# Leaving masked block pairs out of the value products of a hybrid attention layer

## The chip, the cores and the metric

The kernel runs on one core of one Trainium2 chip. The metric is device microseconds (us) from start to end of one launch. Three runs of the kernel before gave 876.66, 875.55 and 874.41 us; their median, 875.55 us, is the time before.

## The reference, cut to what matters

One decoder layer handles a prompt of 1,024 tokens and eight samples of eight tokens. After a modulated norm and one wide input projection, the columns split into a Mamba-2 group (convolution, chunked scan) and a sparse-attention group of 8 query heads of 64, which share 2 key/value heads (four query heads each). Both groups are normed, concatenated, projected back, scaled and added to the input.

The change touches the attention of the prompt. For each block of 128 queries there are three branches. The compressed one attends to means of 32 keys. The selected one gathers the top 16 blocks of 64 keys; a prompt of 1,024 has exactly 16, so it is plain causal attention. The window one masks with

```
dist = q_pos[:, None] - kw_pos[None, :]
mw = ((dist >= 0) & (dist <= WINDOW) & (kw_pos[None, :] >= 0))[None, :, None, None, :]
pw = masked_softmax(sw, mw)
o_w = jnp.einsum('bqkgl,blkd->bqkgd', pw.astype(q.dtype), kv_w[:, :, 1])
```

with WINDOW = 512. A masked pair of query and key has a probability of zero, so it adds nothing to the output, which is a product of probabilities and values.

## The kernel before, in words

All work is written out by hand for each engine inside `build_layer`, with semaphores between engines. The first part (projections, scan, the sample group) is not touched. The second part, from about 545 us to the end, is one list of steps, the string `ORDER` with 523 letters. Every engine walks through the same list in the same order (`for (what, u), again in zip(STEPS, AGAIN)`) and does its own share of each step; steps in which an engine has no share are passed over. Nothing is planned at run time: an engine stops only where a step waits on a semaphore.

The prompt's queries are cut into eight tiles `i` of 128. For each tile and branch, `S` (TensorE, line 2617) makes scores, `SOFTMAX` (VectorE's maximum on line 1984, ScalarE's exponentials on line 1431) turns them into probabilities `PROB`, `TURNP` (VectorE, line 2000) transposes these in place in squares of 32x32, `PV` (TensorE, line 2641) multiplies by the values, `COPY` (ScalarE, line 1438) takes the result out of PSUM into `OT`, and `BACK` (TensorE, line 2651) turns it back. `CV` (line 2626) is the compressed branch's value product. `OUT` (line 2584) is the output projection of tiles that are ready, and TURN/YTURN (line 2555) turn its operands. OUT steps are mixed in between the attention steps.

`PV` has a number `u` from 0 to 15: even is the selected branch and odd the window branch of tile `u // 2`. It has `VALUE_TILES[u]` steps, one per tile of 128 keys: 1 to 8 for the selected branch (36 in all), and 1, 2, 3, 4, 5, 5, 5, 5 for the window branch (30). That makes 66 `v` letters in `ORDER`.

Since `TURNP` transposes only inside 32x32 squares, one PV step works on 16 pairs (b, j): key block b of 32 keys and query block j of 32 queries. For each pair and each of the two key/value heads there is one matmul, in 32-bit floats:

```
for b in range(4):
    for j in range(4):
        q, c = slice(32 * j, 32 * j + 32), again * P + 32 * b
        for kv in range(KVH):
            ins = nc.tensor.matmul(bank(4 + j, 0, P)[HALF[kv]]..., VREP[k, a + again][q, ...], PROB[k][q, ..., c:c + 32],
                                   start=(again == 0 and b == 0), stop=(last and b == 3))
```

Query block j sits in partitions 32j to 32j+31, so it uses the j-th group of 32 rows of TensorE's array and writes PSUM bank 4+j; the key/value head picks one of two halves of 64 columns. The array is thus used as eight tiles of 32 rows by 64 columns, one for each (j, kv). In a step each of the eight tiles gets four matmuls, one per key block b, and a step has 32 matmuls. The first step of a `u` waits for TURNP's transposes, for the values and for the COPY of the `u` before (its four banks); the last matmul of its last step raises `s_values`, for which COPY waits.

One 32-bit matmul stands in the trace as two matmul records (PE), each with a weight load (PEld) of its own.

Of the kernel before, what the change touches and what calls it, by code (L numbers as in the profile page):

```python
# [49 lines left out]
WIN = 512  # L50
# [6 lines left out]
P = 128  # L57
# [79 lines left out]
def build_layer(nc, A, O, where, ncols, gate_dram, out_dram, y_dram, v_dram):  # L137
    ctx = ExitStack()
    with ctx:
# [447 lines left out]
        imp, least, cand, last, drop = (st[:, 110:126], st[:, 126:127], st[:, 128:142], st[:, 142:143], st[:, 144:160])  # L587
# [154 lines left out]
        VALUE_TILES = [min(u // 2, WIN // P if u % 2 else TT) + 1 for u in range(2 * TT)]  # L742
# [21 lines left out]
        def out_part(u, again):  # L764

            return again // 4, again % 4


        LATE = {("YTURN", 7, 0): 0, ("TURN", 7, 0): 1, ("OUT", 7, 0): 0, ("OUT", 7, 1): 1,
                ("BACK", 14, 0): 2, ("YTURN", 8, 0): 3, ("OUT", 8, 0): 2, ("OUT", 8, 1): 3}  # L770
# [7 lines left out]
        for n, ((what, u), again) in enumerate(zip(STEPS, AGAIN)):  # L778
# [26 lines left out]
            for *use, emptied_at, signal in uses:  # L805
# [5 lines left out]
                if use in LATE:  # L811
                    b = LATE[use]
# [1209 lines left out]
        def _(pe):  # L2022
# [143 lines left out]
            for i in range(TT):  # L2166
                j = i % 4
# [376 lines left out]
            for (what, u), again in zip(STEPS, AGAIN):  # L2544
                if what in ("GATE", "YSCALE", "SCALE", "RES", "SQUARE", "ROOT", "FINAL", "SUM", "COPY", "SOFTMAX", "TURNP", "CT", "WGATE", "SAMPLE"):
                    continue
                tile = MIX[u] if what in OUTPUT else None
                r = rows(tile) if what in OUTPUT else None
                if what in ("YTURN", "TURN"):
                    pe.wait_ge(s_scaled, SCALED["SCALE" if what == "TURN" else "YSCALE", u])  # L2550
                    for part in ((what,) if u in APART else ("YTURN", "TURN")):
                        bank_free(part, u, 0)
                        M = Yt(tile) if part == "YTURN" else Q3[:, tile, :]
                        for c in range(4):
                            ins = nc.tensor.transpose(use_bank(part, u, 0)[:, c * r:(c + 1) * r], M[0:r, c * P:(c + 1) * P], ident[0:r, 0:r])
                        ins.then_inc(s_fill, 1)
                    continue
                if what == "OUT" and u == 0:
                    if again == 0:
                        pe.wait_ge(s_wo_in, 16)  # L2560
                        pe.wait_ge(wload[0], 16 * WLOADS[0] + 16)
                        pe.wait_ge(*EMPTY["YTURN", u, 0])
                        bank_free("OUT", 0, 0)
                    if again == 4:
                        pe.wait_ge(*EMPTY["TURN", u, 0])
                    k = again
                    for half in range(2):
                        ins = nc.tensor.matmul(use_bank("OUT", 0, 0)[SR * half:SR * half + SR], mixT(tile, k // 4)[:, k % 4 * r:(k % 4 + 1) * r],
                                               wo[:, k, half * 512:(half + 1) * 512], start=(k == 0), stop=(k == KT8 - 1))
                    if k == KT8 - 1:  # L2570
                        ins.then_inc(s_out, 2)
                    continue
                if what == "OUT":
                    half, n = out_part(u, again)
                    if again == 0:
                        pe.wait_ge(*EMPTY["YTURN", u, 0])
                    if half == 0 and n == 2:
                        pe.wait_ge(*EMPTY["TURN", u, 0])
                    if u == 1 and half == 0:
                        pe.wait_ge(s_wo_scaled, 2 * n + 2)  # L2580
                    if n == 0:
                        bank_free("OUT", u, half)
                    for k in range(2 * n, 2 * n + 2):
                        ins = nc.tensor.matmul(use_bank("OUT", u, half)[0:r], mixT(tile, k // 4)[:, k % 4 * r:(k % 4 + 1) * r], wo[:, k, half * 512:(half + 1) * 512],  # L2584
                                               start=(k == 0), stop=(k == KT8 - 1))
                    if n == 3:
                        ins.then_inc(s_out, 1)
                    continue
                if what == "QT":
                    if u:  # L2590
                        bank_free("QT", u, 0)
                        queries_turned(u)
                elif what == "S":
                    i, k, h, nh = UNITS[u]
                    a, n, step = keys(u)
                    if k == "c":
                        pe.wait_ge(*EMPTY["QT", i, 0])
                    if nh == 1:
                        pe.wait_ge(s_swapped, 6)
                    if u >= 2:  # L2600
                        pe.wait_ge(s_exp, u - 1)
                    base = u % 2 * 1024
                    if k == "c":
                        for g in range(GQ):
                            for kv, q in enumerate(HALF):
                                at = base + kv * 512 + g * NCB
                                ins = nc.tensor.matmul(PS[:, at:at + NCB], QD[i % 2][q, kv * GQ + g, :], KcT[q, 0:NCB], start=True, stop=True)
                        ins.then_inc(s_scores, 1)
                        continue
                    if nh > 2:  # L2610
                        for x in range(2):
                            o = PS[:, base + x * 512:base + x * 512 + nh // 2 * step].rearrange("p (h s) -> p h s", s=step)
                            nc.tensor.matmul(o, identb, masks[:, 3 * P - step:].unsqueeze(1).broadcast_to([P, nh // 2, step]), start=True, stop=False)
                    for x, pair in enumerate(zip(*score_parts(u))):
                        for half, (hh, lo, m, c) in enumerate(pair):
                            stop = nh <= 2 or x == nh // 2 - 1
                            ins = nc.tensor.matmul(PS[:, base + c:base + c + m], QD[i % 2][HALF[half], hh, :], keys_on(half, k, i, hh // GQ, lo, m),  # L2617
                                                   start=nh <= 2, stop=stop)
                    ins.then_inc(s_scores, 1)
                elif what == "CV":  # L2620
                    pe.wait_ge(s_pturned, TURNED["CT", u])
                    bank_free("CV", u, 0)
                    for h in range(AH):
                        for j in range(4):
                            q, a = slice(32 * j, 32 * j + 32), h // GQ * 256 + j * HD
                            ins = nc.tensor.matmul(use_bank("CV", u, 0)[q, h * HD:(h + 1) * HD], C[q, 32 * h:32 * h + 32], Vbd[q, a:a + HD],
                                                   start=True, stop=True)
                    ins.then_inc(s_cv, 1)
                elif what == "PV":
                    i, k = u // 2, "sw"[u % 2]  # L2630
                    a = max(0, i - WIN // P) if k == "w" else 0
                    if again == 0:
                        pe.wait_ge(s_pturned, TURNED["TURNP", LAST_TURN[i, k]])
                        pe.wait_ge(*VALUES_IN[k, i])
                        bank_free("PV", u, 0)
                    last = again == VALUE_TILES[u] - 1
                    for b in range(4):
                        for j in range(4):
                            q, c = slice(32 * j, 32 * j + 32), again * P + 32 * b
                            for kv in range(KVH):  # L2640
                                ins = nc.tensor.matmul(bank(4 + j, 0, P)[HALF[kv]].rearrange("p (g q) -> p g q", g=GQ),
                                                       VREP[k, a + again][q, b * P + kv * HD:b * P + kv * HD + HD],
                                                       PROB[k][q, kv * GQ:kv * GQ + GQ, c:c + 32],
                                                       start=(again == 0 and b == 0), stop=(last and b == 3))
                    if last:
                        ins.then_inc(s_values, 1)
                elif what == "BACK":
                    pe.wait_ge(s_copied, u + 1)
                    bank_free("BACK", u, 0)
                    for g in range(GQ):  # L2650
                        ins = nc.tensor.transpose(use_bank("BACK", u, 0)[:, g * P:(g + 1) * P], OT[:, g * P:(g + 1) * P], ident)
                    ins.then_inc(s_fill, 1)
# [136 lines left out]
```

## Time and profile before

| | |
|---|---|
| median of three runs | 875.55 us (874.41 to 876.66) |
| the profiled execution's own time | 879.68 us |
| its span, first to last instruction | 877.9 us |
| TensorE busy | 825.9 us, 94% of the span |
| VectorE, ScalarE, GpSimd busy | 60%, 41%, 30% |
| mean granted TensorE clock | 0.99 of full speed |

In the rows further down, PE is TensorE's matmuls, PEld its weight loads, DVE VectorE, ACT ScalarE, POOL GpSimd and SP SyncE. L2641 is line 2641 of the kernel. An `xN` counts records; `[a <-who]` at the end of a timeline row says that the engine was idle for a us before the row, and what released it. "issue" means that nothing in the profile was waited for.

### The profile page before, as it was taken

How to read it: one execution, taken by the hardware profiler on the slowest of the kernel's cores; microseconds unless marked ns; L12 is line 12 of the kernel's file. 1: busy time of each engine (PE TensorE's matmuls, PEld its weight loads, DVE VectorE, ACT ScalarE, POOL GpSimd, SP SyncE). 2: the span in 40 equal slices, each digit the busy share in tenths (PEclk: the TensorE clock that was granted, in tenths of full speed). 3: DMA queues.
4: the chain of work that ended last, by engine and by line, in shares of the span. 5: the costliest groups of instructions: out<-in, count | busy, mean ns of one | idle time of the engine just before them, and what ended most of it. 6: DMA issues, size and time to landing. Idle time of an engine off the chain costs nothing. (4 is left out here: it accounts for less than half of the span.)

```text
span 877.9 us, 20074 instructions
## 1 busy us (share of the span) xinstructions
PE 825.9 (94%) x8505; PEld 539.6 (61%) x8505; DVE 530.6 (60%) x1095; ACT 358.5 (41%) x739; POOL 260.4 (30%) x216
## 2 busy tenths in 40 slices
PE   3999999999999999998999998788998999999997
PEld 2447998877788756657555455544556564655563
DVE  2146652376788744457435446878877777766632
ACT  4041002011222245547224237765666656454623
POOL 2048879350000043226311010437301230301121
PEclk9999999999999999999999999899999999999999
DMA  9953265454020000301942451900011011012102
GB/s 303 344 193 103 62 211 209 197 192 161 32 74 1 25 5 1 97 1 42 371 159 70 148 173 26 291 21 28 25 37 63 2 28 49 27 51 74 61 4 96
DMA packets 45410, 89.04 MB, mean 101 GB/s; under 512 B 4388, under 2 KB 26076, under 8 KB 43210
## 3 DMA queue, kind: packets, MB, share of 16 engines
q1 hardware_dynamic: 38202, 54.94, 19.6%
q0 software_dynamic: 6080, 31.79, 10.3%
q8 instruction: 67, 1.10, 0.5%
q10 hardware_dynamic: 1040, 1.05, 0.4%
q14 instruction: 21, 0.17, 0.1%
HBM read 75.49 MB, written 16.40 MB: 105 GB/s over the span
## 5 line engine op out<-in xcount | busy, mean ns | idle before, releaser
L2198 PE MATMUL PS<-W,hT 128*128 128x512 f32 x256 | 113.0, 594 | 0.0
L1984 DVE CUSTOM_DVE_ANT_0 PS<-PS,consts 128x640 f32<-128x640 f32 (+5 forms) x96 | 77.4, 835 | 31.5 <-PE PS L2617 31.3
L2198 PEld LDWEIGHTS PS<-W,hT 128*128 128x128 f32 x256 | 47.9, 190 | 55.7 <-issue 54.8
L1103 POOL TENSOR_TENSOR Q<-Q,U 128x512 f32<-128x512 f32 x16 | 20.3, 1266 | 171.5 <-DVE U L2018 146.6
L1431 ACT ACTIVATE hT<-PS,small 128x128 f32<-128x128 f32 (+7 forms) x64 | 46.9, 741 | 50.2 <-DVE small L1984 49.1
L2584 PE MATMUL PS<-U,Y 128*128 128x512 f32 x128 | 60.1, 602 | 0.0
L2584 PE MATMUL PS<-U,Q 128*128 128x512 f32 x128 | 59.1, 598 | 0.0
L1431 ACT ACTIVATE T<-PS,small 128x640 f32<-128x640 f32 (+4 forms) x64 | 41.8, 666 | 26.5 <-DVE small L1984 25.5
L2000 DVE STREAM_TRANSPOSE hT<-hT 128x1024 f32<-128x1024 f32 (+6 forms) x29 | 42.8, 1488 | 2.0 <-ACT hT L1431 1.9
L2617 PE MATMUL PS<-KTsw,W 64*128 64x512 f32 (+3 forms) x128 | 40.4, 534 | 1.6 <-ACT KcTs L1423 1.2
L2584 PEld LDWEIGHTS PS<-U,Q 128*128 128x128 f32 x128 | 23.5, 190 | 29.0 <-issue 28.9
L2584 PEld LDWEIGHTS PS<-U,Y 128*128 128x128 f32 x128 | 22.7, 190 | 26.3 <-issue 25.2
L1628 DVE SCALAR_TENSOR_TENSOR U<-T,small,U 128x512 f32<-128x512 f32 x48 | 36.1, 752 | 1.7
L2617 PE MATMUL PS<-KTsw,T 64*128 64x320 f32 (+3 forms) x128 | 36.2, 478 | 0.4 <-ACT T L1431 0.4
L2000 DVE STREAM_TRANSPOSE T<-T 128x1280 f32<-128x1280 f32 (+3 forms) x29 | 36.2, 1266 | 0.1
L1131 POOL TENSOR_TENSOR W<-W 128x1024 f32<-128x1024 f32 (+1 forms) x8 | 18.8, 2353 | 48.8 <-ACT W L1416 27.2
L2093 PE MATMUL PS<-T,hT 128*128 128x512 f32 x64 | 31.3, 633 | 1.2 <-DVE hT L1466 1.2
L2153 PE MATMUL PS<-W,U 128*128 128x144 f32 (+1 forms) x192 | 32.1, 317 | 0.0
L1559 DVE TENSOR_TENSOR Q<-PS,Q 128x256 f32<-128x256 f32 x28 | 11.5, 423 | 32.3 <-PE PS L2153 31.9
L2247 PE MATMUL PS<-hT,W 128*128 128x256 f32 x128 | 30.5, 382 | 0.0
L2153 PEld LDWEIGHTS PS<-W,U 128*128 128x128 f32 x192 | 28.4, 190 | 1.7
L2153 PE MATMUL PS<-W,hT 128*128 128x144 f32 (+1 forms) x160 | 27.7, 325 | 0.0
(545 smaller groups left out, 1850.2 us busy)
## 6 DMA issues: line engine op xcount, KB each, us to landing
W<-in_w_in SPq DMA_DIRECT2D x4, 2048.0 KB, 7.9
W<-in_w_ada SPq DMA_DIRECT2D x7, 1024.0 KB, 13.5
U<-in_x_prompt SPq DMA_DIRECT2D x8, 512.0 KB, 11.2
W<-in_w_ada SPq DMA_DIRECT2D x2, 2048.0 KB, 8.6
U<-in_state_win_kv POOLq DMA_DIRECT2D x8, 512.0 KB, 5.4
W<-in_x_prompt SPq DMA_DIRECT2D x8, 512.0 KB, 3.4
out_y_prompt<-W SPq DMA_DIRECT2D x8, 512.0 KB, 3.0
out_new_win_sample<-in_state_win_kv POOLq DMA_DIRECT2D x1, 4032.0 KB, 24.3
```

The source lines that it names most:

```text
L1103: nc.gpsimd.tensor_tensor(Q3[:, i, :], Q3[:, i, :], spare, ALU.add).then_inc(s_added, 1)
L1131: nc.gpsimd.tensor_tensor(x, x, fin_g[0:rows(MIX[u])].rearrange("p (h c) -> p h c", h=2), ALU.mult).then_inc(s_added, 1)
L1431: ins = act.activation(PROB[k][:, hh, 0:n * P], S[:, m, :], ACT.Exp, bias=sneg_m[u % 2][:, m:m + 1], scale=-1.0, accum_out=dsum[i % 2][:, ...
L1628: ins = nc.vector.scalar_tensor_tensor(o, r[:, k:k + 512], w, o, ALU.mult, ALU.add)
L1984: ins = nc.vector.tensor_tensor_reduce(x, x, strip(u), 1.0, -NEG, ALU.add, ALU.min, sneg_m[u % 2][:, m:m + 1])
L2000: ins = nc.vector.transpose(x, x)
L2093: ins = nc.tensor.matmul(bank(i), hT3[:, k, i * P:(i + 1) * P], Wkv[:, k, :], start=(k == 0), stop=(k == KT8 - 1))
L2153: ins = nc.tensor.matmul(slot(n, m), left, right, start=(k == 0), stop=(k == 3))
L2198: ins = nc.tensor.matmul(bank(z_bank(u)), hT3[:, k, i * P:(i + 1) * P], w, start=(k == 0), stop=(k == KT8 - 1))
L2247: ins = nc.tensor.matmul(out, left[:, h], right, start=(k == 0 and m in (1, 2, 7)), stop=(k == 3), skip_group_check=m in (3, 4, 5, 6))
L2584: ins = nc.tensor.matmul(use_bank("OUT", u, half)[0:r], mixT(tile, k // 4)[:, k % 4 * r:(k % 4 + 1) * r], wo[:, k, half * 512:(half + 1) * ...
L2617: ins = nc.tensor.matmul(PS[:, base + c:base + c + m], QD[i % 2][HALF[half], hh, :], keys_on(half, k, i, hh // GQ, lo, m), start=nh <= 2, ...
```

## The change

A function `key_blocks(u, again, j)` names the range of key blocks that query block j needs, and PV passes over the other pairs. In the last tile of every `u`, the one on the diagonal, query block j keeps key blocks 0 to j. In the first tile of a window `u` with i of 4 or more, which is the far edge of the window, it keeps blocks j to 3. All other tiles keep all 16 pairs. The flags that start and stop an accumulation move to the first and last block that is kept. `ORDER`, all waits and all other steps stay.

```diff
+        def key_blocks(u, again, j):
+
+            if again == VALUE_TILES[u] - 1:
+                return 0, j + 1
+            if u % 2 and u // 2 >= WIN // P and again == 0:
+                return j, 4
+            return 0, 4
+
...
                     for b in range(4):
                         for j in range(4):
+                            lo, hi = key_blocks(u, again, j)
+                            if not lo <= b < hi:
+                                continue
                             q, c = slice(32 * j, 32 * j + 32), again * P + 32 * b
                             for kv in range(KVH):
                                 ins = nc.tensor.matmul(bank(4 + j, 0, P)[HALF[kv]].rearrange("p (g q) -> p g q", g=GQ),
                                                        VREP[k, a + again][q, b * P + kv * HD:b * P + kv * HD + HD],
                                                        PROB[k][q, kv * GQ:kv * GQ + GQ, c:c + 32],
-                                                       start=(again == 0 and b == 0), stop=(last and b == 3))
+                                                       start=(again == 0 and b == lo), stop=(last and b == hi - 1))
                     if last:
                         ins.then_inc(s_values, 1)
```

## Rows read from the trace of the kernel before

**Rows 1.** The page's busy time by engine, over the whole span.

```profile
PE 825.9 (94%) x8505; PEld 539.6 (61%) x8505; DVE 530.6 (60%) x1095; ACT 358.5 (41%) x739; POOL 260.4 (30%) x216
```

**Rows 2.** Busy time by engine (count) in stretches of the step list, granted clock, DMA share.

```profile
600.00:660.00 60.00, 56.33 (x710) 29.22 (x702) 50.13 (x91) 39.57 (x90) 17.90 (x10) 1.00 0.11 32
660.00:720.00 60.00, 56.79 (x1328) 36.36 (x1326) 45.86 (x88) 35.77 (x77) 9.63 (x9) 0.97 0.10 32
```

**Rows 3.** Records of the value products' line: count, ns min/median/max, first and last start.

```profile
L2641 PE MATMUL PS<-hT,Y x1024: 264/268/319, 599.0 to 838.5; 32*64 32x128 f32 x171
...
L2641 PE MATMUL PS<-hT,Vs x960: 264/268/471, 549.8 to 826.2; 32*64 32x128 f32 x192
...
L2641 PE MATMUL PS<-T,Vw x960: 264/268/319, 558.6 to 849.0; 32*64 32x128 f32 x192
...
L2641 PE MATMUL PS<-T,Y x960: 264/268/468, 626.0 to 849.9; 32*64 32x128 f32 x192
...
L2641 PE MATMUL PS<-hT,hst x192: 267/268/319, 728.3 to 836.7; 32*64 32x128 f32 x192
...
L2641 PE MATMUL PS<-hT,cmpm x128: 267/268/318, 774.3 to 837.7; 32*64 32x128 f32 x128
```

**Rows 4.** TensorE's waits from 545 us on: total us, times, longest.

```profile
PE PS L2641 <- issue: 8.1, 9, 1.6
PE PS L2651 <- ACT OTb L1438: 2.5, 3, 0.9
PE PS L2626 <- issue: 2.3, 1, 2.3
```

**Rows 5.** TensorE's timeline, bursts on 8, 8, 1, 2, 4 tiles; last CV's durations (ns).

```profile
709.01 2.10 PE L2641 MATMUL PS<-T,Y 32*64 32x128 f32 x128
...
712.34 1.21 PE L2641 MATMUL PS<-T,Y 32*64 32x128 f32 x64
...
653.73 0.60 PE L2463 MATMUL PS<-consts,Q 128*128 128x128 f32 x4
...
449.61 1.09 PE L2529 MATMUL PS<-U,T 128*64 128x128 f32 x16
...
692.71 1.10 PE L2626 MATMUL PS<-Vbd,KcTs 32*32 32x64 f32 x64
...
L2626 PE MATMUL PS<-Vbd,KcTs x512: 211/214/239, 546.1 to 804.6; 32*32 32x64 f32 x171
```

**Rows 6.** Timeline of TensorE: bursts broken by a wait for nothing shown.

```profile
574.75 1.09 PE L2626 MATMUL PS<-Vbd,KcTs 32*32 32x64 f32 x63 [2.31 <-issue]
...
598.70 0.48 PE L2641 MATMUL PS<-hT,Vs 32*64 32x128 f32 x17 [1.51 <-issue]
...
664.07 0.69 PE L2641 MATMUL PS<-T,Vw 32*64 32x128 f32 x30 [1.63 <-issue]
...
726.41 0.91 PE L2641 MATMUL PS<-hT,Y 32*64 32x128 f32 x39 [1.24 <-issue]
...
770.79 0.99 PE L2641 MATMUL PS<-hT,Y 32*64 32x128 f32 x48 [1.36 <-issue]
...
829.18 1.74 PE L2641 MATMUL PS<-hT,Y 32*64 32x128 f32 x99 [0.52 <-issue]
```

**Rows 7.** Busy time by engine (count) between one such break and a later one.

```profile
598.69:664.06 65.37, 60.07 (x883) 32.10 (x883) 54.10 (x99) 42.51 (x95) 19.21 (x11) 1.00 0.12 34
664.06:726.40 62.34, 59.52 (x1387) 37.84 (x1386) 45.24 (x88) 36.67 (x80) 13.21 (x11) 0.97 0.09 28
726.40:770.78 44.38, 42.48 (x883) 24.79 (x883) 35.61 (x58) 25.93 (x51) 8.26 (x8) 1.00 0.11 38
770.78:829.17 58.39, 57.79 (x881) 30.62 (x881) 39.34 (x66) 33.02 (x61) 8.25 (x8) 1.00 0.20 64
```

**Rows 8.** The DMA queue that carries instructions: packets, MB, share of 16 engines.

```profile
q8 instruction: 67, 1.10, 0.5%
```

**Rows 9.** Granted clock (third number from the right end, before DMA share) after the break at 664 us.

```profile
664.00:667.00 3.00, 2.93 (x45) 0.65 0.46 180
```

**Rows 10.** Timeline of TensorE right behind that break, and the same score unit's start elsewhere.

```profile
664.69 0.72 PE L2617 MATMUL PS<-KTx,T 64*128 64x320 f32 x1
...
666.96 3.04 PE L2641 MATMUL PS<-T,Y 32*64 32x128 f32 x128
...
711.04 0.53 PE L2617 MATMUL PS<-KTsw,W 64*128 64x320 f32 x1
```

## The prediction

> **What bounds the kernel now.** I read first the busy time by engine: TensorE is busy for 825.9 of the 877.9 us of the span, 94%, and VectorE, the next, for 60% [rows 1]. The reader is to see that only TensorE's time counts, unless the change makes it so much faster that another engine comes up. In the stretch of the value products this holds too: in the 60 us from 600 TensorE works 56.33 and VectorE 50.13 us [rows 2]. What TensorE waits for there comes second. The longest item is "issue", a wait for nothing that the profile shows: 8.1 us in nine waits ahead of value products and 2.3 us ahead of one CV; the largest wait for another engine, on COPY, is 2.5 us [rows 4].
>
> Third, the value products themselves. Their records add up to 1024 + 3 x 960 + 192 + 128 = 4,224 [rows 3], which is 66 steps of 64. So a step of 32 matmuls has 64 records and as many weight loads.
>
> Fourth, and this decides, what one step costs. A burst of one step takes 1.21 us, and one of two steps 2.10 us [rows 5]; a record on its own lasts 0.27 us (median 268 ns) [rows 3]. In the long burst the starts are thus (2.10 - 0.27) / 127 = 0.0144 us apart. This can be read in two ways: each record costs TensorE 14.4 ns, and fewer records cost less; or each of the eight tiles of the array takes its own records one after the other, every 8 x 0.0144 = 0.115 us, all eight at once. Bursts of the same 128 columns on fewer tiles tell which. On one tile four records take 0.60 us: (0.60 - 0.27) / 3 = 0.110 us a record. On two tiles sixteen take 1.09 us: (1.09 - 0.27) / 15 = 0.055, and 0.109 for each tile. CV has half the columns (64) on four tiles: its record lasts 0.21 us, (1.10 - 0.21) / 63 = 0.0141, and 0.057 for each tile, half as much [rows 5]. One, two, four and eight tiles all give the same 0.11 us for 128 columns of one tile. So a tile's own chain sets the time, and a step lasts as long as its longest chain.
>
> **The change, part by part.** It removes matmuls and adds nothing: no wait, no DMA, no work on another engine; no step moves. In 20 of the 66 steps, 16 on the diagonal and 4 on the window's edge, 6 of 16 pairs go: 12 of 32 matmuls, 24 records and 24 weight loads a step. Over all that is 480 of 4,224 records and as many loads.
>
> *The chains.* On the diagonal query block 0 keeps one key block, block 1 two, block 2 three and block 3 all four. The two tiles of block 3 still do 4 matmuls, or 8 records: 8 x 0.11 = 0.88 us, what they did before. On the edge the same holds for block 0. The work that is taken out lay beside the longest chain in every shortened step, so its first-order worth is nothing. Could tiles that are done early start the next step? A whole step gives block 3's tiles four matmuls again, so their chain only runs on. An edge step could make up for a diagonal one where the two touch, but between them stands the COPY of the first, for which the second's banks wait.
>
> *The tail of a burst.* By tile pace the burst of one step should take 0.27 + 7 x 0.11 = 1.04 us and that of two 0.27 + 15 x 0.11 = 1.92; they take 1.21 and 2.10 [rows 5], 0.17 and 0.18 more, so this extra comes once a burst: tiles start one behind the other. With only two tiles in the last round some of it may go. Each of the 16 `u` ends in a diagonal step, so the worth lies between 0 and 16 x 0.18 = 2.9 us. I take a third, 1.0 us, since the first round still has all eight tiles.
>
> The Trainium skill, page "TensorE: Matmul & The Clock Gate", section "Part 3: Packing small matmuls — row/col tiling", gives a packed group the length of one matmul plus about 4 ns for each further tile. By that rule six tiles fewer in the last round would save 24 ns in each of 16 steps, 0.4 us as an estimate, and the sum would give 875.2 us; the row's 0.17 us a burst is the larger bound.
>
> *The instruction stream.* What are the "issue" waits? They break bursts in the middle [rows 6], which no semaphore does. Between one of them and a later one TensorE has 883 + 883 matmul records and loads, then 1387 + 1386, then 883 + 883, then 881 + 881 [rows 7]. The instruction queue moved 67 packets of 1.10 / 67 = 0.0164 MB [rows 8], and the page counts 8505 + 8505 records and loads [rows 1]: 254 a packet. The distances are then 7, 11, 7 and 7 packets (252 records each, and the waits that are not counted). So TensorE stops where a packet ends and the next one hasn't come. A step of the value products uses up 128 records in some 0.91 us, half a packet, faster than any other work. With 960 records and loads fewer, 3.8 packets of 67 need not be fetched, and at the same time every later packet boundary slides: by 48 records and loads for each shortened step ahead of it. The break at 664.07, with seven shortened steps ahead of it, moves 336 later, to the end of the next burst at 666.96; the boundary before it falls onto that burst's start. What this is worth can't be read from a row. Bounds: the two largest items, 2.31 us in CV and the 664 us break, go without replacement; or a break arises where there is none now. The break at 664 costs 1.63 us, and behind it the clock is granted at 0.65 on average over 3 us, so part of them at the lower of its two levels, 1.2 instead of 2.4 GHz [rows 9]: the score unit from 664.69 to 666.96 takes 2.27 instead of the 1.30 us from 711.04 to 712.34, and the burst at 666.96 3.04 instead of 2.10 us [rows 5, 10]. That is 1.63 + 0.97 + 0.94 = 3.5 us in all. The upside is 3.5 + 2.3 = 5.8 us, the downside one more such event and one more plain break of 1.3 us [rows 6], 4.8 us. I take 0, as neither end is nearer by any row: fewer packets speak for a gain, but the boundaries are shuffled.
>
> *Sum.* 879.68 us of the profiled execution less 1.0 gives 878.7. That execution was 4.1 us over the median, so I put the same difference on the median: 875.55 - 1.0 = 874.6 us, which is no change by what a measurement of this kernel can tell (0.3%, 2.6 us; the three runs shown differ by 2.25 us).
>
> **Rivals.** (a) *Records count, not tiles.* If 14.4 ns a record were the pace, 480 fewer would give 480 x 0.0144 = 6.9 us: 868.6. The even pace at eight and four tiles speaks for it, the pace of one and two tiles against it. On the page named above, section "Wait — 56ns, not 53.3ns?", starts of matmuls never come closer than about 25 ns; by that 480 records would be worth 12 us as an estimate, but the trace's 14.4 ns contradict it.
>
> (b) *The instruction stream gains.* Breaks at 574.75 and 664.07 vanish: 875.55 - 1.0 - 5.8 = 868.7. For it speak fewer packets, and that seven shortened steps lie ahead of the break at 664.07; against it, that 46 of 66 steps stay whole and use up packets as fast as before.
>
> (c) *The instruction stream loses.* A packet boundary slides into a burst that is whole now, such as those at 709.01 and 712.34 [rows 5], and TensorE stops long enough for the clock to fall: 875.55 - 1.0 + 4.8 = 879.4, slower. It decides from one break of about 1.6 us that is new while the old ones stay. Against it: fewer packets; and three of four breaks brought no lower clock (1.00 in the stretches from 598.69, 726.40 and 770.78 [rows 7]).
>
> (d) *The pairs are not left out or others are.* The ranges follow the masks (b up to j on the diagonal, b from j on at a distance of 512), and the flags move along, so I give it no chance of its own.
>
> **How the numbers follow.** Forecast, chains unchanged and the stream about even: 0.52. Rival (a) 0.10, rival (b) 0.20, together 0.30 for faster; rival (c) 0.18 for slower. The range goes from 868.6 (a, b) to 879.4 (c), as leaving out either side whole would leave out too much; the forecast's own is 872.9 to 878.2, the two sides of 0.3%.
>
> **What the profile after would show.** Records on L2641 fall to 3,744, TensorE's to 8,025, the instruction packets to 63 or 64. If the chains set the time, a lone diagonal step of 40 records takes 1.04 to 1.21 us, and a burst of a full and a diagonal step (104 records) 1.92 to 2.10. If records count, they take 0.27 + 39 x 0.0144 = 0.83 and 1.75 us. The breaks should stand at other places, whole packets apart, and their sum should tell (b) from (c). The prediction is wrong if the lone diagonal step falls to 0.9 us or less, if "issue" waits change by more than 3 us, or if waits on COPY or VectorE grow by that much.

## The result: slower, by three quarters of a per cent

After takes 881.23 us (median of 16 runs, 876.66 to 886.26), before on the same chip 874.96 us (16 runs, 868.65 to 878.20): a ratio of 1.0075 with a 95% interval of 1.005 to 1.010. The forecast was 874.6 us and no change; the end was on the side of rival (c), at a price above the one given there (879.4 us). Ratios here and below leave out runs that lie more than 1.5% above the fastest of their kernel: four of the 12 of after with 96 instructions added (884.45 to 884.93 us), one of after with 64 (1,674.92) and one of before (881.93).

The page of after, span, busy time and instruction queue:

```profile
span 876.0 us, 19114 instructions
...
PE 823.0 (94%) x8025; PEld 539.8 (62%) x8025; DVE 528.1 (60%) x1095; ACT 358.5 (41%) x739; POOL 260.8 (30%) x216
...
q8 instruction: 64, 1.05, 0.5%
```

480 records and 480 loads less than before [rows 1], 64 packets for 67 [rows 8], and the busy time of TensorE hardly less: 823.0 for 825.9 us. This profiled execution took 877.84 us, less than most runs of after, as that of before took more (879.68 us) than any of the 16 runs of before. The two spans alone would have told the wrong sign, so the verdicts below rest on runs, and profiles are used for places.

The value products (now line 2652) in after's timeline: start, us, records. A burst of two whole steps, one of a whole and a diagonal step, one of an edge and a whole step, and a lone diagonal step:

```profile
659.25 2.10 PE L2652 MATMUL PS<-T,Vw 32*64 32x128 f32 x128
...
588.61 2.08 PE L2652 MATMUL PS<-T,Vw 32*64 32x128 f32 x104 [0.17 <-issue]
...
702.69 2.09 PE L2652 MATMUL PS<-T,Vw 32*64 32x128 f32 x104
...
710.24 1.13 PE L2652 MATMUL PS<-T,Y 32*64 32x128 f32 x40
```

The reader is to see that 104 records take as long as 128, and 40 nearly as long as the 64 of before, 1.21 us [rows 5]. The work taken out was beside the longest chain.

TensorE's waits from 545 us on (total us, times, longest), those for nothing that is shown and those for COPY, and the longest of those for nothing shown in the timeline:

```profile
PE PS L2652 <- issue: 9.4, 11, 3.4
PE PS L2662 <- ACT OTb L1446: 2.5, 3, 0.9
PE PS L2634 <- issue: 1.4, 1, 1.4
...
PE PS L2625 <- issue: 1.2, 1, 1.2
```

```profile
570.63 2.40 PE L2652 MATMUL PS<-hT,Vs 32*64 32x128 f32 x46 [3.45 <-issue]
...
629.47 2.09 PE L2652 MATMUL PS<-hT,Vs 32*64 32x128 f32 x128 [1.07 <-issue]
...
667.65 0.86 PE L2634 MATMUL PS<-Vbd,KcTs 32*32 32x64 f32 x44 [1.37 <-issue]
...
724.04 0.69 PE L2652 MATMUL PS<-hT,Y 32*64 32x128 f32 x31 [0.94 <-issue]
...
757.29 0.43 PE L2625 MATMUL PS<-KTsw,T 64*128 64x320 f32 x1 [1.19 <-issue]
...
763.30 0.47 PE L2652 MATMUL PS<-hT,Vs 32*64 32x128 f32 x14 [1.70 <-issue]
```

Those that break a burst stand at other records than in before [rows 6]: 46 records before the end of the burst near 565 us, where before had none, and none at 598 us. The one at 629.47 breaks nothing: it stands ahead of the first step of a `u`, and before has it too:

```profile
631.00 2.09 PE L2641 MATMUL PS<-hT,Vs 32*64 32x128 f32 x128 [1.16 <-issue]
```

Counting tells the two kinds apart. Number everything that the trace holds of TensorE's program (records, loads, waits and the like) in the order of time. From 545 us on, each "issue" wait of over 0.15 us stands either at a number that leaves 193 or 194 when it is divided by 256, as all of [rows 6] do, or at the first record of a `u`, where PV waits for semaphores that the profile does not name (the wait at 631.00 leaves 166). In all 18 profiles of this case it is so, with 165 waits at such numbers (remainders 193 to 195). So a packet holds 256 instructions, and a wait at such a number, called a break from here on, is TensorE at a standstill at a packet's end. An engine thus stops not only where a step waits on a semaphore. A packet end is a place where a break can come, not one where it must: before has 45 packet ends behind 545 us and breaks at eight.

### The profile page after: what moved, and what is told of

It reads as the page before. It is cut to its first block and busy times, and to the rows that moved or that the text cites. A ratio compares the mean times of both kernels' runs of the same rounds, so it can differ in the third digit from the quotient of the medians.

```text
span 876.0 us, 19114 instructions
## 1 busy us (share of the span) xinstructions
PE 823.0 (94%) x8025; PEld 539.8 (62%) x8025; DVE 528.1 (60%) x1095; ACT 358.5 (41%) x739; POOL 260.8 (30%) x216
## 3 DMA queue, kind: packets, MB, share of 16 engines
q1 hardware_dynamic: 38202, 54.94, 19.5%
q8 instruction: 64, 1.05, 0.5%
q10 hardware_dynamic: 1040, 1.05, 0.4%
## 5 line engine op out<-in xcount | busy, mean ns | idle before, releaser
L2592 PEld LDWEIGHTS PS<-U,Q 128*128 128x128 f32 x128 | 23.5, 190 | 29.0 <-issue 28.9
L2652 PE MATMUL PS<-hT,Vs 32*64 32x128 f32 x912 | 18.7, 291 | 10.1 <-issue 6.7
```

## The experiments

The theories, as they stood before the runs: **P**, the time follows where instruction packets end in the work; **C**, a lighter use of the array lets the clock fall; **E**, tiles that end earlier change another engine's waits; and later **D**, fewer pairs cost time wherever packets end. Ratios are to before on the same chip, with 95% intervals.

**As many instructions, nearly as little work.** Pairs that after leaves out stand as matmuls of one query column:

```diff
-                            if not lo <= b < hi:
-                                continue
+                            w = 32 if lo <= b < hi else 1
...
-                                                       PROB[k][q, kv * GQ:kv * GQ + GQ, c:c + 32],
-                                                       start=(again == 0 and b == lo), stop=(last and b == hi - 1))
+                                                       PROB[k][q, kv * GQ:kv * GQ + GQ, c:c + w],
+                                                       start=(again == 0 and b <= lo), stop=(b < lo or last and b == 3))
```

(The matmul's output is cut to the same columns.)

> Every pair that the change leaves out stands again, but with one query column in place of 32 (4 columns a matmul in place of 128). So TensorE does nearly as little arithmetic as after, and has as many records, weight loads and instruction packets as before, in the same places. Theory P (instruction packets: what costs the 6 us is where packet ends fall and what waits there) expects the time of before, within 2.5 us of the runs of before on the same chip, with the issue waits at the places of before. Theory C (a lighter use of the array lets the clock fall) and theory E (the earlier ends of tiles set another engine's waits) expect the time of after: 5 to 7 us over before.

874.20 us against 873.39: 1.0015 (0.9986 to 1.0045). As many records as before, nearly as little arithmetic as after, and the 6 us are gone. Two breaks in its timeline:

```profile
597.50 0.48 PE L2651 MATMUL PS<-hT,Vs 32*64 32x128 f32 x17 [1.79 <-issue]
...
722.02 0.91 PE L2651 MATMUL PS<-hT,Y 32*64 32x128 f32 x39 [1.23 <-issue]
```

These are the 17 and 39 records of before [rows 6], to the record. Of the six breaks of [rows 6] three stand here at the same instruction numbers; those at 574.75, 664.07 and 770.79 did not come in this execution. C and E, as they were put, fall here: what matters is how many instructions there are, not how many columns they work on. (The 480 weight loads that after lacks are back too, so this run alone does not part their number from their place; the next ones do.)

**Only the edge steps shortened.** The two lines of `key_blocks` for the diagonal are taken out:

```diff
-            if again == VALUE_TILES[u] - 1:
-                return 0, j + 1
```

> Only the edge half of the change: the four steps at the far edge of the window leave out their pairs (96 matmul records of the 480), the 16 diagonal steps stay whole. Until 702 us nothing differs from before. Theory P expects the issue waits up to 702 us as before and others behind that, and a time within 3 us of before in either direction. Theories C and E expect a share of the loss, a fifth by the records: 1 to 1.5 us over before.

877.99 us against 873.39: 1.0056 (1.0026 to 1.0085). Four steps, a fifth of the records, bring three quarters of after's loss. No theory had that size right: P's bound of 3 us was passed (the interval reaches down to 2.3 us), and a share of a fifth (C, E) is outside the interval. That the loss isn't shared out by work speaks for P. The profile is of its quickest run (873.27 us), so it doesn't show where the loss lies.

**Packet ends moved without a change in the work.** The first two runs add waits that are already met ahead of TensorE's second wait at the start (two such waits make one instruction, so 128 for 64 and 256 for 128):

```diff
+            for _ in range(128):
+                pe.wait_ge(s_ident_in, 16)
             pe.wait_ge(s_vec_in, 6 * 16)
```

> The kernel after, with 64 instructions more at the very start of TensorE's program (waits that are already met, in a stretch of the first 10 us in which TensorE sits idle). All later packet ends fall 64 instructions earlier. Theory P expects another time than after, by 2 us or more in either direction, with the issue waits at other places. Theories C and E expect the time of after, 5 to 7 us over before, give or take 1.

> The kernel before, unchanged but for 128 instructions more at the very start of TensorE's program (waits already met), which moves all later packet ends by half a packet. Theory P expects a time that differs from before by 2 us or more in either direction, without any change in the work. Theories C and E expect the time of before within 1 us.

After with 64: 876.09 us, 1.0023 (0.9995 to 1.0051), some 4 us better than after. Before with 128: 891.13 us, 1.0181 (1.0141 to 1.0221). The second number is not clean: 128 such instructions held TensorE for 12.85 us at the start, and its first value product came 7.3 us later than in before (557.1 for 549.8 us). The other 10 us came after that.

```profile
20.73 0.35 PE L2031 MATMUL PS<-consts,Y 72*128 72x72 f32 x1 [12.85 <-issue]
```

So the runs that follow use instructions that hide better, 16 matmuls of one row by one column for each 64 instructions:

```diff
+            for _ in range(16):
+                nc.tensor.matmul(bank(7, 500, 501)[0:1], Y[0:9, 1024:1025], ident[0:9, 0:1], start=True, stop=True)
             pe.wait_ge(s_vec_in, 6 * 16)
```

In the timeline of the run of after with 128 they take 1.74 us, in which TensorE would wait for a load; the next work starts at 9.80 us, and in before at 9.65:

```profile
8.13 1.74 PE L2037 MATMUL PS<-consts,Y 9*1 9x1 f32 x64
9.80 0.38 PE L2039 MATMUL PS<-consts,Y 72*128 72x72 f32 x1
```

The two kinds of filling agree on where TensorE stops. All nine breaks of before with 128 met waits stand at instruction numbers at which before with 128 by small matmuls has a break too, though the next work starts at 20.73 us in the one and at 10.21 in the other. So it is the count that moves the breaks, not a later start. In what follows, a place is the number of instructions added, and a moved copy is a kernel with some added.

> The kernel after, unchanged, so that it stands on the same chip beside the three kernels with moved packet ends, and for a second profile of it. All theories expect 5 to 7 us over before. Theory P (packet ends) expects in its profile the issue waits at the places of the first profile of after: 58 records into the burst near 565 us, in the CV near 667, in the burst near 722, and so on, since the program is the same; their lengths may differ.

> The kernel after with 64 instructions more at the start (16 matmuls of one row by one column, in a stretch in which TensorE waits for a load), so every later packet ends 64 instructions earlier in the work. The waits of the run with 64 met waits took 4 us of the start, these should take under 1 and be hidden. Theory P expects 1 to 3 us over before, as that run had, with waits at other places than after. Theories C (lighter array, clock) and E (other engines) expect the time of after.

> As the run with 64, with 128 instructions: packet ends half a packet earlier. Theory P expects a time of its own, different from after by 2 us or more in one direction or the other. Theories C and E expect the time of after.

> As the run with 64, with 192 instructions: packet ends three quarters of a packet earlier. Theory P expects a time of its own. Over the four places (0, 64, 128, 192) theory P expects a spread of 4 us or more; theories C and E expect a spread of 1 us.

> The kernel before, all 32 matmuls in every step, with 64 instructions more at the idle start (16 matmuls of one row by one column), so that every later packet ends a quarter of a packet earlier in the work. Theory P (only the places of packet ends differ between before and after) expects another time than before, 2 us or more in either direction, and the mean over the four places of before within 1.5 us of the mean over the four places of after. Theory D (fewer pairs cost time by themselves, wherever packets end) expects before at all places 3 us or more under after.

> As the one before it, with 128 instructions, half a packet. The run with met waits in their place gave 891 us, of which some 8 us were spent in the waits at the start; theory P expects 2 to 10 us over before here, theory D the time of before within 1.5 us.

> As the one before it, with 192 instructions, three quarters of a packet. Theory P expects a time of its own, theory D the time of before within 1.5 us.

> The kernel after with 96 instructions more at its idle start, between the places 64 and 128, which stood 0.36% and 0.67% over before. If the time follows the place smoothly it stands 0.3 to 0.7% over; if each packet end counts by itself it can lie outside that by 0.3% or more.

> The kernel after with 160 instructions more, next to the best place so far (192: 0.18% over before). A place that beats before would show 0.3% or more under it; the mean of the four places so far is 0.47% over.

> The kernel after with 224 instructions more, on the other side of the best place so far. Same bounds: under before by 0.3% if there is a lucky place here, else 0.2 to 0.7% over.

> The kernel before, unchanged, for a second profile beside the runs of before on the same chip: the same time within 0.2%, issue waits at the records of its first profile (17 before the end of the burst near 598 us, 39 before the end of the one near 726), and fewer or shorter ones than the three other places of before, which had 11.7 to 15 us of them.

All in one table:

| instructions added | before | after |
|---|---|---|
| 0 | 0.9999 (0.9969 to 1.0029) | 1.0061 (1.0039 to 1.0083) |
| 64 | 1.0114 (1.0080 to 1.0148) | 1.0036 (1.0013 to 1.0059) |
| 96 | | 1.0038 (0.9999 to 1.0077) |
| 128 | 1.0135 (1.0104 to 1.0166) | 1.0067 (1.0044 to 1.0090) |
| 160 | | 1.0025 (0.9993 to 1.0056) |
| 192 | 1.0116 (1.0084 to 1.0148) | 1.0018 (0.9998 to 1.0037) |
| 224 | | 1.0027 (0.9999 to 1.0056) |

Before, with the same work in the same order, is 1.1 to 1.4% slower at each of three other places. In the profiles of the small matmuls' runs, as in those without any, the first value product starts at 546 to 550 us, and 28.0 us follow the start of the last one in every profile, so what the places cost is lost in between. After is slower than before as it stands, but faster than before at each of the three: by 0.8% at 64, 0.7% at 128 and 1.0% at 192 (differences of the ratios; those intervals don't meet). Over the four places that both have, before averages 1.0091 and after 1.0046: on these four places leaving out the pairs is worth some 0.45%, 4 us, while it costs 6 us at the one place of the four at which before is quick. Four places are few, so the size of the gain is rough. So D falls: it expected before under after at all places. P's own expectation that both means lie within 1.5 us was missed too, on the other side: leaving out the pairs is worth something; that the fewer packets are what brings it was not tested by itself. For after the spread over the places is 0.0049, 4.3 us, near the 4 us that P asked for; the places 96 and 160 lie inside the band of their neighbours (96 at its upper end with all 12 runs, whose means give 1.0067), and no place beats before. Other bounds of P were missed as well: after with 128 should have differed from after by 2 us and stands where after does (1.0067 and 1.0061), after with 64 is by its ratio 3.1 us over before where 1 to 3 were expected, and before with 128 is 11.8 us over where 2 to 10 were. The second profile of before has the break 17 records before the end of a burst, near 596 us, but none 39 before the end of the burst near 722.

**The thin kernel at another place.** The kernel of the first run with 32 of the small matmuls at the start, 128 instructions:

> The kernel in which left-out pairs stand as matmuls of one query column, with 128 instructions more at the start: packet ends stand where the run of before with 128 has them. Theory P expects the time of that run within 2.5 us, wherever that lies. Theories by which the arithmetic left out matters (clock, earlier ends) expect a difference from it of 4 us or more.

889.27 us, 1.0161 (1.0117 to 1.0205), where before with 128 had 885.84 and 1.0135. 3.4 us apart, more than the 2.5 us that P gave, with intervals that overlap; and 15 us over the same kernel with no instruction added. The breaks of both, before with 128 first:

```profile
571.31 1.98 PE L2643 MATMUL PS<-hT,Vs 32*64 32x128 f32 x54 [1.48 <-issue]
...
599.26 0.48 PE L2643 MATMUL PS<-hT,Y 32*64 32x128 f32 x17 [1.22 <-issue]
...
669.94 0.86 PE L2628 MATMUL PS<-Vbd,KcTs 32*32 32x64 f32 x44 [1.09 <-issue]
...
720.82 0.66 PE L2643 MATMUL PS<-hT,Vs 32*64 32x128 f32 x21 [1.49 <-issue]
...
768.23 0.69 PE L2643 MATMUL PS<-hT,Vs 32*64 32x128 f32 x30 [1.85 <-issue]
```

```profile
567.80 1.98 PE L2653 MATMUL PS<-hT,Vs 32*64 32x128 f32 x54 [2.82 <-issue]
...
596.57 0.48 PE L2653 MATMUL PS<-hT,Y 32*64 32x128 f32 x17 [1.01 <-issue]
...
669.70 0.86 PE L2636 MATMUL PS<-Vbd,KcTs 32*32 32x64 f32 x44 [1.60 <-issue]
...
721.06 0.66 PE L2653 MATMUL PS<-hT,Vs 32*64 32x128 f32 x21 [1.77 <-issue]
...
770.03 0.69 PE L2653 MATMUL PS<-hT,Vs 32*64 32x128 f32 x30 [1.64 <-issue]
```

54, 17, 44, 21 and 30 records in both: the instruction's number fixes where a break can come; its length, and whether it comes, differ from one execution to the next. In all, "issue" waits before value products add up to 13.3 us in before with 128, and to 8.4 us in the second profile of before as it stands:

```profile
PE PS L2643 <- issue: 13.3, 13, 1.8
```

```profile
PE PS L2641 <- issue: 8.4, 8, 1.6
...
PE PS L2626 <- issue: 2.8, 1, 2.8
```

The Trainium skill, page "Runtime: NRT & Kernel Launch", section "Terms", calls an engine's instruction memory a FIFO that is refilled in blocks of 16 KiB; the queue's 1.05 MB in 64 packets, 16.4 KB each, agree.

## Where after's time went, as far as the profiles show

Both profiles of after have the break in the burst near 565 us (3.45 and 1.32 us), and behind it a long stretch at the lower clock. The 20 us from 560, first in the two profiles of before, then in the two of after (busy us and count by engine; granted clock, DMA share, GB/s):

```profile
560.00:580.00 20.00, 15.13 (x324) 10.21 (x326) 14.49 (x36) 16.83 (x49) 3.75 (x3) 0.91 0.60 156
```

```profile
560.00:580.00 20.00, 15.04 (x326) 10.19 (x324) 13.70 (x38) 15.07 (x38) 3.74 (x3) 0.91 0.64 161
```

```profile
560.00:580.00 20.00, 14.39 (x282) 10.78 (x280) 9.95 (x30) 12.02 (x35) 3.75 (x3) 0.66 0.58 152
```

```profile
560.00:580.00 20.00, 16.53 (x288) 11.85 (x288) 11.57 (x32) 13.65 (x38) 3.76 (x3) 0.66 0.40 105
```

A mean of 0.66 with two levels is 20 x 0.34 / 0.5 = 13.6 us at 1.2 GHz, one of 0.91 is 3.6 us. From this burst's start to that of the next value products it takes 23.4 and 21.4 us in after (565.19 to 588.61, 565.51 to 586.88) and 19.5 and 19.6 in before (568.60 to 588.13, 565.64 to 585.25): 1.8 to 3.9 us lost in one stretch. Before has a break of its own in it, in CV (2.31 us [rows 6], and 2.79), which after has not; after's second profile has the shorter break (1.32 us) and the longer stretch, which leaves the lower clock as the likely cause there. The next stretch gives some back: from the value products near 595 us to those near 622 after needs 27.0 us in both profiles and before 28.9, the break of 1.51 us at 598 being gone. In these executions the two about even out, which fits their times (877.84 and 877.34 us for after, 879.68 and 875.36 for before), but not the medians. Which breaks make a usual run of after 5 to 6 us longer isn't settled: of after only executions quicker than its median were profiled. The breaks' sum does not show it: from 545 us on they add up to 9.2 and 9.3 us in the two profiles of before and to 10.3 and 8.3 in those of after. (In the three moved copies of before they add up to 13.6 to 14.4 us, 4 to 5 us more, which is about half of what those copies lose.) Over all runs listed, the granted clock of after averages 0.983 (18 runs) and 0.987 (8 runs), before's 0.989 (26 runs beside the 8). The lower clock may have its part, but the mean doesn't sort the kernels: the thin kernel averages 0.9855 and before beside it 0.9896, at nearly the same time (1.0015).

## Why the prediction was wrong, point by point

- *What bounds the kernel*: right. TensorE stayed the bound (94%), its waits for COPY are as before (2.5 us).
- *The chains*: right. A diagonal step lasts as long as its longest chain; rival (a) would have had 0.83 us for 40 records and 1.75 us for 104, and they took 1.13 and 2.09.
- *The tail of a burst*: mis-sized, harmlessly. A lone diagonal step gained 1.21 - 1.13 = 0.08 us, a burst of 104 records 2.10 - 2.09 = 0.01; six lone ones and ten others make 0.6 us where 1.0 was taken.
- *The instruction stream*: here it failed, at "I take 0, as neither end is nearer by any row: fewer packets speak for a gain, but the boundaries are shuffled". In the terms of the sum it came to about +6.9 us (6.3 measured, and the 0.6 that the tail gained), more than the downside bound of 4.8, which was one new break with a fall of the clock and one plain break as one profile showed them. That breaks are packet ends, that 3.8 packets fall away (67 became 64; a packet is 256 instructions where 254 were reckoned) and that later ends slide was right. The mechanism of (c), a packet end in a burst that was whole and a stop with a lower clock behind it, is seen near 565 us; that it makes up the loss of a usual run is not shown. What was missed is that the shuffle isn't even: before stood at the best of the four places tried, 1.1 to 1.4% quicker than the three others, so a slide away from it was likely to lose. No row of one profile shows this; it takes runs with the same work at other places. On the average of these places leaving out the pairs does bring 4 us, the way that (b) pointed with its 5.8.
- *The sign that was named* did not come: "issue" waits from 545 us on were 10.7 us in before and 12.0 and 10.0 in the two profiles of after, no change of 3 us, and their sum does not tell (b) from (c).
- *Two landing places that were named*: the boundary at 664 us was put at the end of the burst that follows, and lies shortly behind, in the CV at 667.65 (the same instruction number, 9,409), because that burst's own second step is shortened too. The one before was put at that burst's start; the burst does take 2.43 us there where 2.09 is usual.
- *Chances*: slower had 0.18. The moved copies of before say that this was too little; nothing in the one profile of before could have said so.

## What to carry to other kernels

Where an engine lives on short instructions, a program with fewer of them can get slower: every instruction added or removed moves all later packet ends, and a kernel that was chosen by its time may owe part of it to where they stand. Before such a change is judged by its work, run it and its predecessor at several places (64 to 192 short instructions at an idle start did it here) and compare the means. To save time on packed tiles, shorten the longest chain, not the sum.

## What the runs showed of the hardware that was not expected

Moving packet ends alone, by 64 to 192 instructions of some 17,000, cost the kernel before 10 to 12 us. TensorE's breaks stand 256 instructions apart, or a whole number of times that, to the record, also when the matmuls between are 32 times narrower. And a wait that is already met is not free for TensorE: 128 instructions of them took 12.85 us, 0.10 us each (64 took 5.96), where 64 records of small matmuls (128 instructions with their loads) took 1.74 us.
